# VectorE at the six normalization boundaries of a first transformer block: output tiles taken as they finish, the next weight unit's low part in quarters

### What does this kernel compute?

```python
def layer_norm(x, g, b):
    mu = jnp.mean(xf, axis=-1, keepdims=True)
    var = jnp.mean(jnp.square(xf - mu), axis=-1, keepdims=True)
    return ((xf - mu) * lax.rsqrt(var + LN_EPS) * g + b).astype(x.dtype)

def swiglu_ffn(x, w13, w2):
    a, u = jnp.split(x @ w13, 2, axis=-1)
    return (jax.nn.silu(a) * u) @ w2

for l in range(DEPTH):                 # DEPTH = 2
    h = layer_norm(DEEPNORM_ALPHA * h + 0.5 * swiglu_ffn(h, ffn1_w13[l], ffn1_w2[l]), ...)
    mix = token_mix(h, w_in[l], ...)   # pooling, convolution, retention, then @ w_out
    h = layer_norm(DEEPNORM_ALPHA * h + mix, ...)
    h = layer_norm(DEEPNORM_ALPHA * h + 0.5 * swiglu_ffn(h, ffn2_w13[l], ffn2_w2[l]), ...)
...
x = second_block(h[:, N_META:], ...)   # not touched by the change
```

### What was edited?

In an FFN, the low part of the next stage's first unit is no longer one 128x2048 subtraction ahead of the takes, but four of 128x512, behind takes 2, 3, 4 and 5. In a mixer it is four too, two behind take 5 and two behind take 6. The first quarter holds the wait for ScalarE's rounding. The low part of the second unit comes behind the norm everywhere; at the last boundary (q == 5) it stood ahead of the norm. In a mixer ScalarE squares tiles 0 to 4 ahead of rounding the first unit, tile 5 ahead of rounding the second, and 6 and 7 behind that; before, 4 to 7 came behind both. ScalarE's order in the FFNs is as it was.

```diff
                 high(u0 + 14)
-                square_tiles(q, SLM, range(0, 4))
+                square_tiles(q, SLM, range(0, 5))
                 high(u0 + MIX_UNITS)
+                square_tiles(q, SLM, range(5, 6))
                 high(u0 + MIX_UNITS + 1)
-                square_tiles(q, SLM, range(4, CT))
+                square_tiles(q, SLM, range(6, CT))
                 norm(q)
...
+            def rest_part(n, c):
+
+                s, q = slot_of[n], slice(512 * c, 512 * c + 512)
+                if c == 0:
+                    v.wait_ge(w1_high, highs[n])
+                last = v.tensor_tensor(WLO1[:, s, q], RAW[:, s, q], WHI1[:, s, q].bitcast(F32), ALU.subtract)
+                if c == 3:
+                    last.then_inc(w1_split, 1)
+
...
-            def take_tiles(q, c, sl, first, second):
+            def take_tiles(q, c, sl, unit, parts):
...
                 take(0)
                 take(1)
-                take(2)
-                add(1)
-                take(3)
-                add(2)
-                first()
-                take(4)
-                add(3)
-                take(5)
-                add(4)
-                take(6)
-                add(5)
-                add(6)
-                take(7)
-                second()
-
-            def norm(q, last=lambda: None):
+                for j in range(2, CT):
+                    if j == CT - 1:
+                        add(j - 1)
+                    take(j)
+                    if j < CT - 1:
+                        add(j - 1)
+                    for part in range(4):
+                        if parts[part] == j:
+                            rest_part(unit, part)
+
+            def norm(q):
...
                 if e < 6:
                     low_tile(e, 6)
                     low_tile(e, 7)
-                    last()
...
-                rest(u0 + FFN_STEPS)
-                second = lambda: rest(u0 + FFN_STEPS + 1)
-                take_tiles(q, 0.5 / ALPHA, SLF, lambda: None, second if q == 5 else lambda: None)
-                norm(q, second)
+                take_tiles(q, 0.5 / ALPHA, SLF, u0 + FFN_STEPS, (2, 3, 4, 5))
+                norm(q)
+                rest(u0 + FFN_STEPS + 1)
...
                 rest(u0 + 14)
-                take_tiles(q, 1.0 / ALPHA, SLM, lambda: rest(u0 + MIX_UNITS), lambda: None)
-                norm(q, lambda: rest(u0 + MIX_UNITS + 1))
+                take_tiles(q, 1.0 / ALPHA, SLM, u0 + MIX_UNITS, (5, 5, 6, 6))
+                norm(q)
+                rest(u0 + MIX_UNITS + 1)
```

### What does the profiler show before the change?

One profiled execution on the slowest core, in us unless ns is written; L12 is line 12 of the kernel. 1 busy time (PEld: TensorE's weight loads), 2 busy tenths in 40 slices (PEclk: granted clock), 3 DMA queues, 4 the chain that ended last, 5 costly groups with the idle time before them and its releaser, 6 DMA issues.

```text
span 2171.1 us, 35296 instructions
## 1 busy us (share of the span) xinstructions
PE 2110.9 (97%) x14830; PEld 1928.9 (89%) x14830; DVE 1571.7 (72%) x2374; ACT 1054.7 (49%) x1551; POOL 156.5 (7%) x195
## 2 busy tenths in 40 slices
PE   9999999999999999999999988999999999999997
PEld 8999989999999998999897774898888888579997
DVE  7878998878988798998852667466556346858774
ACT  6443656443644465644552446345445234746653
POOL 1201102201200101200100000000000001100000
PEclk9999999999999999999999999999999999999999
DMA  7665526666566543777331120113222222123552
GB/s 293 224 239 191 211 92 262 233 239 248 211 235 245 205 156 119 273 276 254 126 120 54 59 96 9 58 61 117 97 97 96 98 78 100 37 78 118 189 179 97
DMA packets 48334, 334.93 MB, mean 154 GB/s; under 512 B 5612, under 2 KB 6716, under 8 KB 8880
## 3 DMA queue, kind: packets, MB, share of 16 engines
q1 hardware_dynamic: 38384, 267.47, 34.7%
q0 software_dynamic: 9792, 65.21, 8.0%
HBM read 331.61 MB, written 1.05 MB: 153 GB/s over the span
## 4 chain that ended last, share of the span: by engine, by line
PE 84%; DVE 9%; ACT 3%; issue 2%; DMA 1%; POOL 1%; DVEq 0%; ACTq 0%; POOLq 0%
PE PS L468 83%; ACT WHI L1484 1%; PE PS L1214 1%; DVE WLO L2080 1%; DVE PRE L2436 1%; POOL SUM L571 1%; DVE RSTD L2132 1%; DVE XB L2441 0%; DVE STAT L2648 0%; DVE PL L2194 0%; DVE PL L2121 0%; DMA RAW<-in_up_a 0%; DMA RAW<-in_mix 0%; DVE TM L2595 0%; ACT PR L1895 0%
## 5 line engine op out<-in xcount | busy, mean ns | idle before, releaser
L2080 DVE TENSOR_TENSOR WLO<-RAW,WHI 128x2048 fp32r<-128x2048 f32 (+1 forms) x251 | 572.4, 2285 | 214.1 <-ACT WHI L1484 211.4
L468 PE MATMUL PS<-XB,WHI 128*128 128x256 f32 (+1 forms) x3136 | 702.1, 320 | 6.7 <-DVE XB L2441 2.4
L1484 ACT CAST WHI<-RAW 128x2048 fp32r<-128x2048 f32 (+1 forms) x251 | 474.9, 1895 | 283.3 <-DMA RAW<-in_dn_c 78.1
L468 PEld LDWEIGHTS PS<-XB,WHI 128*128 128x128 f32 x3136 | 523.0, 191 | 51.3 <-issue 8.9
L468 PE MATMUL PS<-XHI,WHI 128*128 128x272 f32 (+1 forms) x1760 | 497.9, 289 | 4.2 <-ACT XHI L1492 4.2
L468 PE MATMUL PS<-XB,WLO 128*128 128x256 f32 (+1 forms) x1568 | 498.0, 318 | 0.0
L468 PE MATMUL PS<-XHI,WLO 128*128 128x272 f32 (+1 forms) x1760 | 489.4, 287 | 0.0
L468 PE MATMUL PS<-XLO,WHI 128*128 128x272 f32 (+1 forms) x1760 | 481.2, 287 | 2.3 <-DVE XLO L2126 2.3
L468 PEld LDWEIGHTS PS<-XHI,WHI 128*128 128x128 f32 x1760 | 328.3, 188 | 8.2 <-issue 7.1
L468 PEld LDWEIGHTS PS<-XLO,WHI 128*128 128x128 f32 x1760 | 322.2, 188 | 4.1 <-DVE XLO L2126 3.6
L468 PEld LDWEIGHTS PS<-XHI,WLO 128*128 128x128 f32 x1760 | 325.7, 188 | 0.0
(11 more groups left out here) (376 smaller groups left out, 2516.6 us busy)
## 6 DMA issues: line engine op xcount, KB each, us to landing
AW<-in_ada POOLq DMA_DIRECT2D x48, 1024.0 KB, 7.1
RAW<-in_up_c SPq DMA_DIRECT2D x44, 1024.0 KB, 4.9
RAW<-in_up_a SPq DMA_DIRECT2D x42, 1024.0 KB, 5.1
RAW<-in_up_b SPq DMA_DIRECT2D x42, 1024.0 KB, 5.0
RAW<-in_mix SPq DMA_DIRECT2D x30, 1024.0 KB, 4.9
RAW<-in_dn_a SPq DMA_DIRECT2D x22, 1024.0 KB, 4.9
RAW<-in_dn_b SPq DMA_DIRECT2D x22, 1024.0 KB, 4.9
RAW<-in_dn_c SPq DMA_DIRECT2D x22, 1024.0 KB, 4.9
```

Source lines behind the costliest of these rows:

```text
L468: return pe.matmul(o, w, x, start=first, stop=last)
L1484: act.copy(WHI1[:, s, 0:w], RAW[:, s, 0:w]).then_inc(w1_high, 1)
L2080: v.tensor_tensor(WLO1[:, s, 0:w], RAW[:, s, 0:w], WHI1[:, s, 0:w].bitcast(F32), ALU.subtract)\
```

### How long did it take before?

| what | before |
| --- | --- |
| measured time, median of 3 | 2175.29 us (2175.22 to 2176.02) |
| span of the profiled execution | 2171.1 us, no time beside the span is given for it |
| PE (TensorE matmul) busy | 2110.9 us, 97% |
| PEld (weight load) busy | 1928.9 us, 89% |
| DVE (VectorE) busy | 1571.7 us, 72% |
| ACT (ScalarE) busy | 1054.7 us, 49% |
| POOL (GpSimd) busy | 156.5 us, 7% |
| mean granted TensorE clock | 0.994 of full speed |
| chain that ended last, by engine | PE 84%, DVE 9%, ACT 3%, issue 2%, DMA 1%, POOL 1% |

### What was predicted before the run?

The prediction took TensorE to set the pace where the change acts. Gains of 0.50 + 0.28 + 0.21 + 0.6 = 1.6 us, less 0.2 for quarters delaying a take, led to 2173.9 us, range 2171.6 to 2175.8.

### What happened to the run time?

Change in run time: +0.3%.

The change made the kernel slower: 2182.56 us as the median of 5 runs (2179.48 to 2183.95), against 2175.22 us before (2171.70 to 2176.02). The ratio is 1.003 (0.3% slower), with a 95% interval of 1.0019 to 1.0041; the difference of the medians is 7.3 us.

The account below looks back on a forecast made before the run.

Parts of the forecast that it names:

- TensorE sets the pace at a boundary: At the boundaries, only TensorE's idle time behind its last tile can be won: 1.47 us over the third to sixth.
- four quarters of about 0.6 us lie between the takes: In the FFNs, the low part is moved, not removed; 2.29 us over four fits TensorE's pace, but barely.
- The waits of 0.50 and 0.28 us: TensorE's idle time ahead of the sums at the third and fourth boundary, both counted in full as gain.
- nothing happens at the first two boundaries: At the first two boundaries no TensorE wait ahead of the sums was found, so no gain was expected.
- the second unit's low part leaves the path at the sixth boundary: Sums' first matmul to variance: 2.69 us against 2.10 at the fifth, so 0.6 us won; work fits VectorE's later 3.60.
- the mixer's wait of 0.21 us at the fifth boundary: TensorE's idle time ahead of the sums at the fifth boundary, 0.21 us, counted in full as gain.
- The named way to the other side: At four FFN boundaries quarters delay the last take by 0.3 us, the gain of waits fails: 2176 us; no own chance.
- a time more than 0.2% slower: Whole kernel: the outcome slower by over 0.2% (4.35 us), given a chance of 0.04.
- the promised gain: Over the third to sixth boundary: 0.50 + 0.28 + 0.21 + 0.6 = 1.6 us, less 0.2 for delayed takes.

### Why was the prediction wrong?

The main cause of the loss: the quarters (the four subtractions of 128x512) were put where GpSimd adds the finished tiles, and VectorE's subtraction and GpSimd's add held each other up. A quarter took 1.26 us there instead of 0.6 to 0.7, a step of VectorE (take, add of squares, quarter) took 1.88 us against 1.37 us for a tile on TensorE, and so TensorE waited 8.6 us ahead of the sums, against 1.5 us before. With GpSimd's adds cut to 16 columns the changed kernel had quarters of 0.71 us, a step of 1.37 us and a time of 2174.01 us; with all four quarters ahead of the takes, and so clear of GpSimd's adds, it took 2173.45 us. The change as made took 2182.56 us.

The Trainium skill, page "SBUF — State Buffer", section "Who interferes with whom", states that a VectorE instruction with two SBUF inputs contends with a GpSimd instruction that reads SBUF. The section "Summary: rules for kernel authors" of that page adds that the second one to issue is blocked until the first finishes. The traces agree: the quarter and the add of squares have both inputs in SBUF and grow beside GpSimd's add, the quarter from 0.7 to 1.26 us, and the add of squares from 0.43 to 1.01 us where each quarter was put ahead of it. The quarter that began at 537.98 us, under a GpSimd add, ended 0.55 us behind that add, about the length of a quarter alone. The take, with one input in PSUM, took 0.43 us also beside GpSimd's adds, as in these rows of DVE and POOL before the change:

```profile
537.67 0.43 DVE L2162 SCALAR_TENSOR_TENSOR PL<-PS,PL 128x272 f32<-128x272 f32 x1
537.59 4.61 POOL L571 TENSOR_TENSOR SUM<-SUM,PL 128x272 f32<-128x272 f32 x5
```

- That TensorE sets the pace at a boundary, and that the most to be won is its idle time behind the last tile: right for the kernel before, and right about where to look; with the change VectorE's step of 1.88 us took over the pace in the FFNs. The stretch from the last matmul on the tiles to the variance decided the outcome, summed over six boundaries 16.65 us before and 23.65 us after; these 7.0 us are nearly all of the 7.3 us between the medians.
- That four quarters of about 0.6 us lie between the takes, and that TensorE's pace leaves room for them, barely: this step failed. The size was taken from a subtraction that ran alone (2.29 us over four). With that size the sum is right: take, add and quarter make 1.37 us where GpSimd's adds are cut to 16 columns. Beside full adds they make 1.88 us, 0.5 us over the pace, four times at each FFN boundary. That comes to 2.0 us, which is what the first boundary lost (2.62 to 4.62 us). The waits of 0.50 and 0.28 us that were to be won at the third and fourth boundary became 2.14 us each.
- That nothing happens at the first two boundaries, because no wait is seen there: right for the second, the mixer's (2.23 and 2.22 us). Wrong for the first, for the same reason as above: no wait to be won is no safety against a new one. Nor was the first free of a wait: with GpSimd's adds cut to 16 columns in the kernel before, its stretch fell from 2.62 to 2.22 us.
- That the second unit's low part leaves the path at the sixth boundary and wins 0.6 us: right. From the first matmul on the sums to the variance it was 2.69 us before and 2.11 after (1067.17 to 1069.28), and VectorE's later idle time, 3.60 us before, took the work in and still was 1.40 us. The contention of that boundary's own quarters ate the gain: its stretch went from 3.45 to 4.61 us.
- That the mixer's wait of 0.21 us at the fifth boundary goes: right, and the gain was larger: the stretch went from 2.59 to 2.16 us. In a mixer a tile comes about every 2.8 us (takes at 865.25, 868.08 and 870.92 us), which leaves room for two quarters, even though two took 1.84 us together beside GpSimd's add.
- The named way to the other side, quarters that delay a last take by half a quarter, 0.3 us, at each FFN boundary and so 2176 us, had the right direction with the wrong size: the stretches grew by 2.0, 1.6 and 2.6 us at the first, third and fourth boundary. There was no contention in it, and a time more than 0.2% slower was given a chance of 0.04.

The trace before had the sign. On the timeline of DVE before the change, an add of squares that began while GpSimd was adding took 0.66 us, and one that began between two of GpSimd's adds 0.43:

```profile
209.67 0.66 DVE L2169 TENSOR_TENSOR SUM<-SLF 128x272 f32<-128x272 f32 x1
...
210.97 0.43 DVE L2169 TENSOR_TENSOR SUM<-SUM,SLF 128x272 f32<-128x272 f32 x1
```

GpSimd's first add of that boundary ran from 209.26 to 210.03 us, over the start of the first of these; its second add ended at 210.96 us, just ahead of the other. The prediction named GpSimd's sum as what TensorE waits for, and did not ask what that sum would share with the work moved beside it.

Of the promised gain the part that does not hang on the FFN quarters can be had: the kernel with the quarters ahead of the takes has 15.34 us over the six boundaries against 16.65. But 0.5 of these 1.3 us, at the third and fourth boundary, goes with an earlier landing of the unit's DMA: at the third, ScalarE's rounding, which waited for it, began 11.73 us ahead of the last matmul on the tiles, and 9.95 us before the change. Whether the change or chance did that was not tried, and the whole kernel's ratio of 0.9994, interval 0.9985 to 1.0004, does not tell the kernel from the one before.

### What carries over to other kernels?

Cost an instruction that is moved by its time beside its new neighbours, not by its time alone: a VectorE operation with two inputs in SBUF, put beside GpSimd adds, took 1.26 us instead of 0.7. Where two engines hold each other up, add both of their times within one period of the engine that sets the pace. Here a quarter of 0.6 us and GpSimd's add of 0.77, each read where it ran alone, and the add of squares of 0.35 from its start to the next come to an estimate of 1.7 us a tile, against a tile every 1.37 us. So changing the order only moved the wait: with the quarter behind the add of squares or ahead of it the step was 1.88 us, and the kernel took 2182.56 or 2184.56 us. An engine that is 7% busy over the span can still decide what a boundary costs.

### What was unexpected of the hardware?

A wait of 2.1 us on TensorE sometimes cost more than the wait. At the fourth boundary of the changed kernel, behind an idle time of 2.14 us, the statistics' matmuls fell to the lower granted clock (0.50 from 753 to 756 us, which is 1.2 GHz of 2.4). The pair on the squares took 1.11 us instead of the 0.62 of the third boundary, and the variance came 2.98 us behind the sums' first matmul instead of 2.21, 0.8 us more. The timelines of PE and DVE follow, then the window over them (busy time of PE, PEld, DVE, ACT and POOL, granted clock of 0.83, DMA share, GB/s):

```profile
751.56 1.18 PE L468 MATMUL PS<-SUM,ONES 128*128 128x272 f32 x4 [2.14 <-POOL SUM L571]
752.58 0.95 PE L468 MATMUL PS<-PL,ONES 128*128 128x272 f32 x2
753.32 1.11 PE L468 MATMUL PS<-SLF,ONES 128*128 128x272 f32 x2
...
754.54 0.44 DVE L2207 TENSOR_TENSOR VAR<-PS,DSQ 128x272 f32<-128x272 f32 x1 [2.39 <-PE PS L468]
```
```profile
749.00:759.00 10.00, 7.86 (x30) 6.09 (x29) 7.39 (x13) 4.69 (x8) 6.10 (x16) 0.83 0.87 331
```

The other three waits of that execution, 2.13, 2.14 and 2.22 us, left the clock at 1.00. In the kernel with each quarter ahead of the add of squares, two of four such waits (2.14 and 2.13 us, at the first and third boundary) were followed by a clock of 0.83 over 10 us. It also shows between executions of the changed kernel: mean clocks of 0.993 went with 2179.48 and 2180.49 us, and of 0.991 with 2182.97 and 2183.95 us. What decides which wait is followed by the lower clock was not tried.
